# Twelve half-row conditioning units of the second layer summed on VectorE, in place of eight on GpSimd

**Profile.** How to read it: one execution, slowest core, us unless ns; L and a number is a source line. 1 busy time by engine, 2 the same in 40 slices (tenths; PEclk the granted TensorE clock), 3 DMA queues, 4 the chain that set the end, 5 groups by cost and what they waited for, 6 DMA issues and landing times.

```text
span 745.3 us, 14854 instructions
## 1 busy us (share of the span) xinstructions
PE 719.6 (97%) x6177; PEld 677.0 (91%) x6177; DVE 502.6 (67%) x894; ACT 394.8 (53%) x632; POOL 125.9 (17%) x91
## 2 busy tenths in 40 slices
PE   5879999999999999999999999999999999999997
PEld 4579888999999999999998988999999999999996
DVE  2364788645589797887756468974569666666674
ACT  2347754534575565656445765554457445544543
POOL 2000102204006455555110010130400000000001
PEclk9799999999999999999998999999999999999998
DMA  9999998728277768686944696383826555555501
GB/s 284 349 294 203 351 330 278 247 86 281 87 245 259 257 207 278 217 266 221 329 129 128 219 290 226 115 282 103 283 69 226 170 174 193 197 171 172 190 34 58
DMA packets 139830, 158.35 MB, mean 212 GB/s; under 512 B 4963, under 2 KB 133108, under 8 KB 139764
## 3 DMA queue, kind: packets, MB, share of 16 engines
q1 hardware_dynamic: 139764, 157.41, 66.3%
HBM read 155.76 MB, written 1.64 MB: 211 GB/s over the span
## 4 chain that ended last, share of the span: by engine, by line
PE 84%; ACT 5%; DVE 4%; issue 3%; SPq 2%; DMA 1%; POOL 0%; DVEq 0%; POOLq 0%; ACTq 0%
PE bank L896 23%; PE bank L897 23%; PE bank L898 23%; PE bank L910 5%; ACT w_hi L1316 2%; PE bank L1219 1%; DVE w_lo L1561 1%; PE bank L950 1%; PE bank L926 1%; ACT work L1472 1%; PE bank L1234 1%; PE bank L1235 1%; DMA direct<-in_w_ada 1%; PE bank L1112 1%; PE bank L1110 1%
## 5 line engine op out<-in xcount | busy, mean ns | idle before, releaser
L896 PE MATMUL bank<-act_hi,w_hi 128*128 128x256 f32 (+1 forms) x1040 | 298.2, 287 | 5.1 <-DVE act_lo L1576 4.4
L1561 DVE TENSOR_TENSOR w_lo<-raw,w_hi 128x2048 fp32r<-128x2048 f32 (+1 forms) x97 | 232.4, 2395 | 97.7 <-ACT w_hi L1316 97.6
L897 PE MATMUL bank<-act_lo,w_hi 128*128 128x256 f32 (+1 forms) x1040 | 294.3, 283 | 0.0
L898 PE MATMUL bank<-act_hi,w_lo 128*128 128x256 f32 (+1 forms) x1040 | 294.3, 283 | 0.0
L1316 ACT ACTIVATE w_hi<-raw 128x2048 fp32r<-128x2048 f32 (+1 forms) x97 | 183.0, 1888 | 146.6 <-PE bank L898 145.9
L896 PEld LDWEIGHTS bank<-act_hi,w_hi 128*128 128x128 f32 (+1 forms) x1040 | 198.7, 191 | 15.6 <-issue 14.3
L897 PEld LDWEIGHTS bank<-act_lo,w_hi 128*128 128x128 f32 (+1 forms) x1040 | 198.8, 191 | 0.1
L898 PEld LDWEIGHTS bank<-act_hi,w_lo 128*128 128x128 f32 (+1 forms) x1040 | 198.7, 191 | 0.0
L896 PE MATMUL bank<-mlp_hi,w_hi 128*128 128x256 f32 x352 | 99.9, 284 | 0.0
L898 PE MATMUL bank<-mlp_hi,w_lo 128*128 128x256 f32 x352 | 99.6, 283 | 0.0
L897 PE MATMUL bank<-mlp_lo,w_hi 128*128 128x256 f32 x352 | 99.6, 283 | 0.0
(11 more groups left out here) (194 smaller groups left out, 858.7 us busy)
## 6 DMA issues: line engine op xcount, KB each, us to landing
direct<-in_w_ada SPq DMA_DIRECT2D x48, 1024.0 KB, 9.2
raw<-in_w_ffn_up SPq DMA_DIRECT2D x44, 1024.0 KB, 5.2
raw<-in_w_in SPq DMA_DIRECT2D x22, 1024.0 KB, 6.4
raw<-in_w_ffn_down SPq DMA_DIRECT2D x22, 1024.0 KB, 5.1
raw<-in_w_out SPq DMA_DIRECT2D x8, 1024.0 KB, 5.4
bias<-toeplitz SPq DMA_DIRECT2D x4, 384.0 KB, 11.6
heads_out<-in_x SPq DMA_DIRECT2D x1, 1024.0 KB, 5.3
out<-heads_out SPq DMA_DIRECT2D x4, 256.0 KB, 2.4
```

Of the source, the lines that this page charges most:

```text
L896: pe.matmul(dst, lh, rh, start=first, stop=False, skip_group_check=check)
L897: pe.matmul(dst, lh, rl, start=False, stop=False, skip_group_check=check)
L898: return pe.matmul(dst, ll, rh, start=False, stop=last, skip_group_check=check)
L1561: nc.vector.tensor_tensor(w_lo[n % RAW][:, s], raw[n % RAW][:, s], w_hi[n % RAW][:, s].bitcast(F32), ALU.subtract).then_inc(lo_done, 1)
```

**Old kernel.**

| | before |
|---|---|
| median of 3 runs | 746.04 us (745.95 to 746.46) |
| the profiled execution | 746.99 us, span 745.3 us |
| TensorE busy | 719.6 us, 97% of the span |
| VectorE busy | 502.6 us, 67% |
| ScalarE busy | 394.8 us, 53% |
| GpSimd busy | 125.9 us, 17% |
| share of the chain that ended last | TensorE 84%, ScalarE 5%, VectorE 4% |
| the first MLP ends | 386 us |
| attention and output projection of the second layer | 396 to 537 us |

**Computes.**

```python
cond = jax.nn.silu(c)                                   # (1, 1024)
for l in range(2):
    mod = cond @ w_ada[l] + b_ada[l]                    # 1024 x 6144 per layer
    sh1, sc1, g1, sh2, sc2, g2 = split(mod, 6)
    h = rms_norm(x, norm1_gain[l]) * (1.0 + sc1) + sh1
    o = concat(attention groups A, B, C, D of h @ w_in[l])
    x = x + g1 * (o @ w_out[l])
    h = rms_norm(x, norm2_gain[l]) * (1.0 + sc2) + sh2
    u = causal_conv3(h @ w_up[l]); gate, val = split(u, 2)
    x = x + g2 * ((silu(gate) * val) @ w_down[l])       # D_FF 2816
return rms_norm(x, final_gain)
```

**Change tried.** Twelve units (0 to 11) of the second layer are summed in the first MLP rather than eight. Each of them now holds half of the rows of a pair's 512 columns (4 row blocks of 128 x 512) rather than all rows of 256 columns. VectorE multiplies each block by its conditioning value and adds it to an accumulator that lies in the buffer of the pair's even unit; TensorE adds up the accumulator's partitions from there. Steps 4 and 7 take two units each, steps 0 to 3, 5, 6, 8 and 9 one. GpSimd's and ScalarE's part is gone. The pairs in the gap between the layers are now units 12 to 15, and the second layer's attention has two TensorE pairs rather than four. The loads are reordered to match.

```diff
--- before.py
+++ after.py
@@ -102,24 +102,25 @@
 
 
 
-PAIR_FROM = [SETUP_ADA, NA // 2]
+PAIR_FROM = [SETUP_ADA, NA // 2 + 4]
 PAIR_TO = NA - 4
 
 
-GAP_PAIRS = {1: [(0, PAIR_TO), (0, PAIR_TO + 2)], 2: [(1, SETUP_ADA), (1, SETUP_ADA + 2)],
+GAP_PAIRS = {1: [(0, PAIR_TO), (0, PAIR_TO + 2)], 2: [(1, NA // 2), (1, NA // 2 + 2)],
              3: [(1, PAIR_TO), (1, PAIR_TO + 2)]}
 GAP_BANKS = {1: (5, 6), 2: (3, 2), 3: (5, 6)}
 GAP_BANK = {p: b for n in GAP_PAIRS for p, b in zip(GAP_PAIRS[n], GAP_BANKS[n])}
-MLP_STEPS = [(2, 4, 6, 8), ()]
-LAG = 2
+SUM_STEPS = [(0, 1, 2, 3, 4, 4, 5, 6, 7, 7, 8, 9), ()]
 
 
 def mlp_ada(l, j):
 
-    if j not in MLP_STEPS[l]:
-        return []
-    first = 2 * MLP_STEPS[l].index(j)
-    return [("ada", l + 1, u) for u in (first, first + 1)]
+    return [("ada", l + 1, u) for u, step in enumerate(SUM_STEPS[l]) if step == j]
+
+
+def summed_pairs(l, j):
+
+    return [(l + 1, u - 1) for _, _, u in mlp_ada(l, j) if u % 2]
 
 
 def gap_units(n):
@@ -279,9 +280,11 @@
     choice()
     choice()
     first_half(9)
-    pair()
+    if l == 0:
+        pair()
     second_half(9)
-    pair_turn()
+    if l == 0:
+        pair_turn()
     s.append(("split_hi", NI))
     maps()
     s.append(("split_lo", NI))
@@ -450,9 +455,6 @@
         unit_used = sem("unit_used")
         direct_used = sem("direct_used")
         ada_summed = sem("ada_summed")
-        ada_scaled = sem("ada_scaled")
-        pool_scaled = sem("pool_scaled")
-        ada_added = sem("ada_added")
         mod_ready = sem("mod_ready")
         mod_done = sem("mod_done")
         ada_rows = sem("ada_rows")
@@ -535,7 +537,11 @@
         def wait_used(eng, a):
 
             if DIRECT[a][1:] in sum_no and DIRECT[a][0] == "ada":
-                eng.wait_ge(ada_summed, sum_no[DIRECT[a][1:]] + 1)
+                _, l, u = DIRECT[a]
+                if u % 2:
+                    eng.wait_ge(ada_summed, sum_no[(l, u)] + 1)
+                else:
+                    eng.wait_ge(ada_turned, ada_no(l, u) + 2)
             else:
                 eng.wait_ge(direct_used, product_no[DIRECT[a]] + 1)
 
@@ -611,8 +617,6 @@
                 pair_no[p] = len(pair_no)
 
 
-        scaled_no = {k: n for n, k in enumerate(k for k in sum_no if k[1] % 2)}
-        multiplied_no = {k: n for n, k in enumerate(k for k in sum_no if k not in scaled_no)}
         product_no = {}
         for e in DIRECT:
             if e[0] == "dsa" or e[1:] not in sum_no:
@@ -667,7 +671,12 @@
 
                     wait_used(sp, a - DSLOTS)
                 slot = direct[a % DSLOTS]
-                if kind == "ada":
+                if kind == "ada" and (l, u) in sum_no:
+                    half, c0 = u % 2, (u - u % 2) * UC
+                    sp.dma_start(slot[:, :].rearrange("p (k n) -> p k n", k=KT // 2),
+                                 w_ada[l].rearrange("(k p) n -> p k n", p=P)[:, 4 * half:4 * half + 4, c0:c0 + 2 * UC]).then_inc(
+                        direct_in[a % DSLOTS], 16)
+                elif kind == "ada":
                     sp.dma_start(slot[:, :].rearrange("p (k n) -> p k n", k=KT),
                                  w_ada[l].rearrange("(k p) n -> p k n", p=P)[:, :, u * UC:(u + 1) * UC]).then_inc(
                         direct_in[a % DSLOTS], 16)
@@ -762,18 +771,23 @@
                     load_direct(direct_at[e])
                 load_mlp(l, 0, "gate", 0)
                 load_mlp(l, 1, "value", 0)
+                for e in mlp_ada(l, 0):
+                    load_direct(direct_at[e])
                 for j in range(STEPS - 1):
                     load_mlp(l, 3 * j + 2, "gate", j + 1)
-                    for e in mlp_ada(l, j):
+                    load_mlp(l, 3 * j + 3, "value", j + 1)
+                    for e in mlp_ada(l, j + 1):
                         load_direct(direct_at[e])
-                    load_mlp(l, 3 * j + 3, "value", j + 1)
                     load_mlp(l, 3 * j + 4, "down", j)
-                for e in gap_units(2 * l + 2):
+                for e in gap_units(2 * l + 2)[0:2]:
                     load_direct(direct_at[e])
                 load_mlp(l, 3 * STEPS - 1, "down", STEPS - 1)
                 if l + 1 < DEPTH:
-                    for i in range(RAW):
-                        load_unit(l + 1, i)
+                    load_unit(l + 1, 0)
+                    load_unit(l + 1, 1)
+                    for e in gap_units(2 * l + 2)[2:4]:
+                        load_direct(direct_at[e])
+                    load_unit(l + 1, 2)
             for q in range(2):
                 for t in range(TT):
                     sp.wait_ge(out_part[t], q + 1)
@@ -796,31 +810,6 @@
                                     pattern=[[-1, P]], channel_multiplier=1)
             nc.gpsimd.affine_select(out=upto[:, :], in_=upto[:, :], compare_op=ALU.is_ge, fill=0.0, base=0,
                                     pattern=[[1, SEQ]], channel_multiplier=-1).then_inc(consts, 1)
-            def ada_sum(l, u):
-
-
-                a, n = direct_at[("ada", l, u)], sum_no[(l, u)]
-                w = direct[a % DSLOTS]
-                if (l, u) in scaled_no:
-                    pool.wait_ge(ada_scaled, scaled_no[(l, u)] + 1)
-                else:
-                    pool.wait_ge(direct_in[a % DSLOTS], direct_value(a))
-                    nc.gpsimd.tensor_tensor(w[:, :].rearrange("p (k n) -> p k n", k=KT),
-                                            w[:, :].rearrange("p (k n) -> p k n", k=KT),
-                                            cond[:, :, 0:1].to_broadcast([P, KT, UC]), ALU.mult).then_inc(pool_scaled, 1)
-                    pool.wait_ge(pool_scaled, multiplied_no[(l, u)] + 1)
-                for step in range(1, 3):
-                    if step > 1:
-
-                        pool.wait_ge(ada_added, 2 * n + step - 1)
-                    m = KT * UC >> step
-                    nc.gpsimd.tensor_tensor(w[:, 0:m], w[:, 0:m], w[:, m:2 * m], ALU.add).then_inc(ada_added, 1)
-                pool.wait_ge(ada_added, 2 * n + 2)
-
-                pool.wait_ge(ada_turned, ada_no(l, u) - 1)
-                half = slice((u % 2) * UC, (u % 2 + 1) * UC)
-                nc.gpsimd.tensor_tensor(ada_row[:, half], w[:, 0:UC], w[:, UC:2 * UC], ALU.add).then_inc(ada_summed, 1)
-
             def inverse_root(n):
 
                 pool.wait_ge(ms_inv, n + 1)
@@ -881,9 +870,6 @@
                                                     ALU.add).then_inc(own_ready, 1)
                 sum_squares(2 * l + 1)
                 inverse_root(2 * l + 1)
-                for j in range(STEPS):
-                    for e in mlp_ada(l, j):
-                        ada_sum(e[1], e[2])
             sum_squares(2 * DEPTH)
             inverse_root(2 * DEPTH)
 
@@ -926,16 +912,16 @@
                     mm = pe.transpose(pair_bank(l, u)[:, ct * P:(ct + 1) * P], ada_row[:, ct * P:(ct + 1) * P], ident[:, :])
                 mm.then_inc(ada_turned, 2)
 
-            def ada_columns(l, u, n):
+            def ada_columns(l, u):
 
 
                 pe.wait_ge(mod_ready, ada_no(l, u))
-                pe.wait_ge(ada_summed, sum_no[(l, u)] + n)
-                for ct in range(2 * n):
-                    c0 = (u % 2) * UC + ct * P
-                    mm = pe.matmul(bank[7][:, ct:ct + 1], ada_row[:, c0:c0 + P], ones[:, 0:1], start=True, stop=True)
-                mm.then_inc(ada_turned, n)
-                turned[0] = ada_no(l, u + n)
+                pe.wait_ge(ada_summed, sum_no[(l, u)] + 2)
+                acc = direct[direct_at[("ada", l, u)] % DSLOTS]
+                for ct in range(4):
+                    mm = pe.matmul(bank[7][:, ct:ct + 1], acc[:, ct * P:(ct + 1) * P], ones[:, 0:1], start=True, stop=True)
+                mm.then_inc(ada_turned, 2)
+                turned[0] = ada_no(l, u + 2)
 
             turned = [SETUP_ADA]
 
@@ -1286,9 +1272,9 @@
                         ada_turn(*pairs[1])
                         turned[0] = ada_no(*pairs[1]) + 2
                     up(j, 1)
+                    for p in summed_pairs(l, j - 1):
+                        ada_columns(*p)
                     down_product(j - 1)
-                    for e in mlp_ada(l, j - LAG)[:1]:
-                        ada_columns(e[1], e[2], 2)
                 down_product(STEPS - 1)
 
             for q in range(2):
@@ -1332,16 +1318,6 @@
 
                 act.wait_ge(ada_turned, ada_no(l, u))
                 nc.scalar.activation(ada_row[:, :], pair_bank(l, u)[:, :], ACT.Copy).then_inc(ada_rows, 1)
-
-            def ada_scale(l, u):
-
-                a = direct_at[("ada", l, u)]
-                w = direct[a % DSLOTS]
-                act.wait_ge(direct_in[a % DSLOTS], direct_value(a))
-                for k in range(KT):
-                    ins = nc.scalar.activation(w[:, k * UC:(k + 1) * UC], w[:, k * UC:(k + 1) * UC], ACT.Identity,
-                                               scale=cond[:, k, 0:1])
-                ins.then_inc(ada_scaled, 1)
 
```

(32 more changed lines are left out.)

**Effect.** The edit hardly moved the run time (+0.33%).

| | before | changed |
|---|---|---|
| median | 746.26 us (745.53 to 746.84, 16 runs) | 748.88 us (745.65 to 751.45, 16 runs) |
| changed over before | | 1.0033, 95% interval 1.0023 to 1.0043 |
| span of the profiled execution | 745.3 us | 749.7 us |
| TensorE busy | 719.6 us, 97% | 720.1 us, 96% |
| VectorE busy | 502.6 us | 507.7 us |

The forecast was 743.1 us and the kernel is slower, by 2.6 us. A second profile of the changed kernel has a span of 744.3 us. The two differ by 5.4 us, and almost all of that is TensorE's granted clock. Stages are therefore compared in the second profile, which keeps 1.00 from the end of setup to the last microseconds.

What follows compares the result with a forecast made beforehand. TensorE's chain was taken as the bound, with VectorE's sums hidden within 17.3 us steps. Two attention pairs removed (4.6 us) less two added column groups (1.6 us) gave 3.0 us less: 743.1 us, range 741.8 to 745.0.

Steps and rivals of the forecast that it cites:

- The two added column groups: First MLP, TensorE: two more column groups of 0.79 us each come in and add 1.6 us.
- VectorE's work fits into a step, so TensorE does not wait: First MLP: VectorE holds 14.9 us in most steps, 17.6 in two, against 17.3 us of matmuls; the sums stay hidden.
- TensorE never waits in the first MLP: First MLP of the kernel before: TensorE is busy for all of 215 to 355 us.
- a pair on the chain gives back its 2.3 us when it is removed: Second layer's attention: two pairs leave TensorE, each 1.86 us of products and 0.44 of turning, taking off 4.6 us.
- The amount of VectorE's work: First MLP: a half row adds 2.8 us to a VectorE step of 12.1 us, with splits of 2.29 us without GpSimd.
- The loads between the layers: Pairs between the layers: second loads wait for the last columns, about ten us ahead of use, which should do.
- The rival that was named: VectorE's sums delay TensorE about 1 us in six of ten steps, plus late loads: 6 us back, 749 us; slower 0.08.

**Why the prediction was wrong.**

The change was forecast to take 3.0 us off and it added 2.6 us. Of the 5.6 us between them about 2.5 are new waits of TensorE in the first MLP, 1.75 are a gain in the attention that did not come, and 1.3 are TensorE's clock, told last. Stages are measured in a profile of the changed kernel that kept its full clock there.

Some words first. A column group is TensorE's adding up of the 128 partitions for one pair of conditioning units; VectorE then takes the result out of its bank. A split is VectorE's subtraction that makes the low part of a weight unit, and taps are its operations for the convolution. A step of the MLP is a gate, a value and a down product, 17.3 us.

**The first MLP got 4.1 us longer, where 1.6 was forecast. This is the main cause, and it alone outweighs what the attention gave back.** With a pair's worth of matmuls put back at both places of the attention, that stage was as long as before (64.57 and 64.58 us) and the MLP's stretch was 206.5 us in place of 202.2. The two added column groups cost their 1.6 us as forecast. The step of the forecast that failed is "VectorE's work fits into a step, so TensorE does not wait": the amount did fit, its order did not. TensorE's new waits are the other 2.5 us, of which 0.2 us are not assigned:

- 1.8 us at the column groups of steps 5 and 8. Steps 4 and 7 finish a pair, and so do the steps ahead of them, so two column groups follow each other by one step. Both write the same bank, so the second needs VectorE to have taken the first. VectorE's list had that taking behind a split and the taps of the same step, which depend on the end of the gate product. It was done 6.1 us behind that end, and TensorE had 5.8 us of work. With the taking moved to the start of VectorE's step the distance of these groups fell from 18.56 and 19.02 us to 18.17 and 18.16, the groups themselves from 1.05 to 0.79 us, and the MLP by 1.77 us (204.52 in place of 206.29). This is the largest part of the loss: VectorE did the same work, and only the place of one 0.15 us operation in its list had changed.
- 0.6 us at the start, where the first sum stands ahead of a split that TensorE waits for; its wait for the taps there grew from 0.4 to 1.0 us. With 30 of the 48 operations of the sums left out it was back at 0.4 us, while the waits at the column groups stayed whole, so these do not come from a shortage of VectorE's time. (That TensorE never waits in the first MLP was read from 215 to 355 us; the 0.4 us lie ahead of it.)
- Within the wait of step 8, 0.46 us was a gate unit that landed late because a half row's load, waiting for its buffer, held SyncE's list. Moving that load took the distance from 19.02 to 18.56 us; in another profile of the changed kernel it was 18.72, so this part varies.

**The step "a pair on the chain gives back its 2.3 us when it is removed" failed for the first of the two pairs.** The attention gained 2.85 us and not 4.6. A pair's work put back at the first place cost 0.37 us, while the second place cost 2.5 us more, its full price. The pair was work that TensorE did while VectorE worked its own list. From one group of turns (at 472.33 us before, 473.39 after) to the end of the selection on VectorE it took 11.4 us before and takes 11.3 us after the change, and to the turns that need its result 16.4 and 16.2 us: the list of VectorE (heads, norm, a 2.3 us split, two rounds of selection), then GpSimd's masks, sets that time, and less work on TensorE mostly makes it wait. The chain of the changed kernel says so:

```profile
478.85 2.21 DVE w_lo L1534
...
484.36 0.37 DVE score L1728
...
485.27 1.15 POOL chosen_bias L868
...
489.56 0.52 PE bank L1205 x3
```

In 480 to 500 us TensorE was busy for all 20.0 us before and for 18.3 after. The pair stood on the chain, but a second chain of nearly the same length ran beside it; the forecast looked at the first alone. Removing both pairs from the kernel before and leaving its first MLP alone gave 744.83 us beside 746.15, 1.3 us and not 4.6; that figure has losses and gains of the clock in it and does not price the places.

**The amount of VectorE's work was forecast well, but the reasoning stopped at the totals.** A multiply and add of the sum took 0.75 us where 0.69 was set, the first operation of an even half row 0.48, so a half row took 2.9 us (34.4 us for twelve) where 2.8 was forecast. Splits did fall from a mean of 2.71 to 2.24 us and the small subtraction from 2.21 to 0.68 us with GpSimd idle, so VectorE's busy time in the MLP hardly rose (159.6 us in 186 to 386 before, 165.3 in 186 to 390 after). The Trainium skill, "SBUF — State Buffer", section "SBUF: two separate sides", says that when VectorE reads two operands from SBUF and GpSimd reads SBUF too, the one that starts first has their shared pair of ports for its whole instruction and the other is blocked. This trace agrees: the small subtraction was three times as long with GpSimd's work beside it, and of the splits most took 2.29 us but the longest 4.49. But for the 0.6 us at the start, it was not the length of the sums that TensorE waited for. It was the place of one short operation in VectorE's list.

**The loads between the layers**, which were to arrive in time though they now wait for the last columns, did: from 186 to 400 us TensorE waited for no load, and the norm behind the MLP was shorter than before (7.3 in place of 10.35 us) only by its clock.

**Granted clock, not in the forecast.** The terms so far sum to 4.1 - 2.85 = 1.3 us, and the medians differ by 2.6. Two profiles of the same changed kernel, 744.3 and 749.7 us, differ by where TensorE ran at half speed (1.2 GHz). The first did so nowhere between setup and the last microseconds. The second did so in 480 to 500 us (mean clock 0.83, the attention's stretch 3.1 us longer) and in the norm behind it (0.83 in 540 to 550 us, 1.4 us longer); another 1.2 us lies in the setup, with a mean clock of 0.86 in place of 0.89 in its first 60 us. The kernel before did it in its profile once, in the norm at 386 us, where it costs 3.1 us. Outside the setup each of these places follows a wait of TensorE (busy 18.3 of 20 us in 480 to 500) or the one-column products of a norm. The Trainium skill, "TensorE: Matmul & The Clock Gate", section "What's actually happening", says that the gate goes by how busy the array has been; the rows here agree with a fall behind idle time, but the same idle time in the attention left the clock at 1.00 in one profile of the changed kernel. Why 12 of 16 runs lose clock and 4 do not, and how the remaining 1.3 us of the median divide between places, stays open. The four runs without the loss took 745.65 to 746.29 us, no better than the kernel before, at 745.53 to 746.84.

The rival that was named (TensorE waits for VectorE in six of ten steps, and for late loads between the layers, 749 us) had the right sign and, by luck, the time: TensorE waited in two steps and at the start, about 2.4 us in all, and not for these loads; the rest of its 6 us was the pair that gave nothing back and the clock.

**What to carry to other kernels.**

Before counting the removed work of an engine as gain, look at what the other engines do at that place: if a second chain (here VectorE's selection, 11.4 us from the same landmark) ends just when the first does, removal turns into a wait. Putting work of the same length back at the place shows what it is worth there (here 0.4 and 2.5 us for 2.3 us of work). When work is moved to an in-order engine with room in its total, check each hand-over for its place in the list: here a 0.15 us operation behind a split and taps held TensorE up in two steps, and one move in the list gave back 1.8 us. Results that share a bank need care when they are due in neighbouring steps: of six column groups only the two that came one step behind another waited.

**What the runs showed of the hardware.**

With GpSimd's work beside it VectorE's subtraction of 128x512 took 2.21 us in the mean, and 0.68 without. And the same program, changed in nothing, has profiles 5.4 us apart, nearly all by TensorE's granted clock: a stage's length is safer to compare than the total, and a total only with its clock beside it.
